# Attention summed by parts: running products turned, values replaced by differences of neighbouring values

## The chip, the cores and the metric

The kernel runs on one core of a Trainium2 chip. The metric is the device time of one execution in microseconds (us); the time before is 2548.67 us, the median of three runs (2547.68 to 2550.94). The engines are named as the profile names them: PE multiplies matrices and transposes (PEld is its weight load, which runs beside it), DVE is the vector engine, ACT the engine of activations and copies, POOL the general-purpose engine, SP the queue that issues most transfers. SBUF is the memory on the core, PSUM the accumulators that PE writes.

## The reference, cut to what matters

One decoder layer over 2048 tokens of width 1024: a projection, a token mixer made of a gated part and a stick-breaking attention, cross-attention over 256 memory tokens, and a mixture of experts. The change touches the stick-breaking attention and the very end, where the final norm scales each token.

```python
def stick_breaking_attention(q, k, v):
    """A[t,s] = beta[t,s] * prod_{s<j<t} (1 - beta[t,j]), s < t."""
    ...
        z = jnp.einsum('bhqd,bhkd->bhqk', qi, kh).astype(jnp.float32) * scale
        strict = key_pos[None, :] < q_pos[:, None]
        log_1mb = jnp.where(strict, jax.nn.log_sigmoid(-z), 0.0)
        after = lax.cumsum(log_1mb, axis=3, reverse=True) - log_1mb
        a = jnp.where(strict, jnp.exp(jax.nn.log_sigmoid(z) + after), 0.0)
        return jnp.einsum('bhqk,bhkd->bhqd', a.astype(vh.dtype), vh)
```

There are 8 heads of 64 channels. With left[s] the product of (1 - beta) over all keys from s up to the query, the weight of key s is left[s+1] - left[s], and the output is the sum over s of that weight times v[s]. The same sum can be written with left[s] times (v[s-1] - v[s]), and a term for the key next to the diagonal, where left is 1.

## The kernel before

Heads are taken in 4 pairs; the two heads of a pair are the two sides of the work, in the two halves of the 64-channel operands. For each pair there are 16 tiles of 128 queries; a tile goes through the keys in chunks of 512, from the chunk with its diagonal (of which it takes 128, 256, 384 or 512 keys) down to chunk 0. A unit is one pair, tile, chunk and side: 320 units, in the list `units`; the first chunk of a tile is called its head. Tiles 0 to 3 need chunk 0 alone, tiles 4 to 7 chunks 1 and 0, and so on.

`attend_stick` writes one instruction stream for each engine, tied by semaphores:

- PE, in steps of two units: the scores of units n and n+1 (`scores`, L747, with a mask for a head, L753), the turn of the two units four back (`turn_pair`, L765), the gather of the two units six back (`gather_values`, L779). The scores of a unit go into one of four PSUM slots.
- ACT: the sigmoid of -z, in place in PSUM (`leave`, L799); the copy of what was turned into SBUF (`copy_turned`, L807); the copy of a finished tile's output (`put_out`, L813).
- DVE: the running product from the diagonal backwards, one scan per unit, from PSUM to the row `left` in SBUF (`scan`, L838). A second operand, `any_row`, is passed over.
- POOL: the difference of neighbouring entries of `left`, which is the weight (L704), in one of eight buffers.
- SP: the loads. For the next pair it issues keys and values of chunk 0 when the pair begins, queries and keys as the last tiles let go of them, and at the end of the pair the values of chunks 3, 2 and 1, each when its last gather is done (L621).

The waits that tie these are

```python
wait_past(pe, scanned, n + 2 - SLOTS)   # scores: the slot's scan two steps back
pe.wait_ge(weight_done, unit + 1)       # turn: POOL's difference
pe.wait_ge(loads.v_loaded[c], 16 * (pair + 1))  # first gather of a chunk in a pair
```

The values of chunk 0 have two buffers (`v_first`), those of chunks 1 to 3 one each (`v_other`).

The end is written in `Finish` and in `run_experts`. 16 tiles of the result so far are loaded, squared on ACT (`square`, L2154), their means taken on DVE (`mean`, L2162), rooted on POOL (`root`, L2168), scaled on DVE (`scale`, L2173) and stored, in groups of four tiles. Rows that belong to late blocks of experts are fetched and added apart (`again`, L2157) and stored by their row numbers (L2195).

Of the kernel before, what the change touches and what calls it, by code (L numbers as in the profile page):

```python
# [585 lines left out]
class StickLoads:  # L586
# [15 lines left out]
    def other_chunks(self, s):  # L602
        self.k_other = s.sbuf("k_other", [P, self.chunks - 1, 2, BANK], F32R)
        self.v_other = s.sbuf("v_other", [P, self.chunks - 1, self.per, 2 * self.head_dim])

# [3 lines left out]
    def values(self, pair, c):  # L609
        return self.v_other[:, c - 1] if c else self.v_first[:, pair % 2]  # L610

# [22 lines left out]
def attend_stick(nc, within, qt, kt, v, loads, out_loads, ident, rows_of, above, yb_t):  # L634
# [19 lines left out]
    SLOTS, W_SLOTS, T_SLOTS, LEFTS = 4, 8, 6, 4  # L654
# [4 lines left out]
    with ExitStack() as stack:  # L659
# [4 lines left out]
        left = s.sbuf("left", [P, LEFTS, tokens + 1])  # L664
        weight = s.sbuf("weight", [P, W_SLOTS, BANK])
# [5 lines left out]
        left_set = s.sem("left_set")  # L671
        z_done, leave_done, scanned, weight_done = (s.sem(n) for n in ("z_done", "leave_done", "scanned", "weight_done"))
# [16 lines left out]
        with nc.Block() as block:  # L689
            @block.gpsimd  # L690
            def _(pool):
                nc.gpsimd.memset(left[:, :, P::P], 1.0).then_inc(left_set, 1)
                nc.gpsimd.memset(any_row[:], 1.0).then_inc(left_set, 1)
                pool.wait_ge(left_set, 2)
                for n, (pair, i, c, side, keys, head_of_tile, _) in enumerate(units):
                    if pair and i < LEFTS // 2 and head_of_tile and side == 0:
                        pool.wait_ge(weight_done, n)
                        nc.gpsimd.memset(left[:, 2 * i:2 * i + 2, (i + 1) * P::P], 1.0).then_inc(left_set, 1)
                        pool.wait_ge(left_set, 2 + (pair - 1) * (LEFTS // 2) + i + 1)
# [1913 lines left out]
```

## Time and profile before

| | |
|---|---|
| time, median of 3 runs | 2548.67 us (2547.68 to 2550.94) |
| profiled execution, and its span | 2550.09 us, 2548.2 us |
| PE, PEld | 2436.3 us (96%), 2024.1 us (79%) |
| DVE, ACT, POOL | 1435.3 us (56%), 1186.4 us (47%), 548.8 us (22%) |
| scans, L838, of 512 keys not at a head | 192, 1270 ns each |
| subtractions, L704 | 320, 911 ns each over all sizes |
| sigmoids, L799 | 320, 536 ns each |
| copies of what was turned, L807 | 320, 531 ns each |

The span is what the profile covers; the profiled execution's own time is 1.9 us more. Busy times are sums over an engine's instructions. A row of the timeline gives the start and the length of a run of like instructions; a wait shows in square brackets with what ended it. The attention stage takes some 381 of the 2548 us; most of the rest is matrix products of the projection and the experts, which the change leaves as they are.

### The profile page before, as it was taken

To read this page: it belongs to the slowest core of one execution; us is meant where nothing else is said; L and a number is where in the kernel's file an instruction comes from. 1 tells how busy PE (TensorE), PEld (TensorE's weight loads), DVE (VectorE), ACT (ScalarE), POOL (GpSimd) and SP (SyncE) were. 2 spreads that over 40 slices of the span, in tenths; PEclk is the share of its full clock that TensorE was granted. 3 is DMA by queue.
4 is the path that set the end of the run, shared out by engine and by line. 5 is a ranking of instruction groups with operands and counts; after the bars stand their busy time and mean duration, and the time that the engine had idled before them with its cause. 6 is when DMAs were issued, how large, how long until landed. Compare 5 with 4: busy or idle time off the path is not lost. (4 is left out here: it accounts for less than half of the span.)

```text
span 2548.2 us, 46051 instructions
## 1 busy us (share of the span) xinstructions
PE 2436.3 (96%) x15690; PEld 2024.1 (79%) x15691; DVE 1435.3 (56%) x1843; ACT 1186.4 (47%) x2115; POOL 548.8 (22%) x654
## 2 busy tenths in 40 slices
PE   9999999999999999999999999799999999999992
PEld 7888888777777788887888888688877888888882
DVE  5221344598898844444343434758988655565654
ACT  5221211387887611233232321447877645465643
POOL 1000011377777400000000000012222211112112
PEclk9999999999999999999999999899999999999996
DMA  7443322304210143423232322549999765586758
GB/s 264 149 149 117 107 87 112 100 31 175 76 36 23 50 158 104 190 63 98 92 116 91 106 84 91 193 150 386 388 380 364 259 229 204 192 289 202 282 176 307
DMA packets 146480, 424.76 MB, mean 167 GB/s; under 512 B 22602, under 2 KB 31306, under 8 KB 145328
## 3 DMA queue, kind: packets, MB, share of 16 engines
q1 hardware_dynamic: 131952, 387.93, 41.3%
q0 software_dynamic: 14400, 35.05, 5.7%
q8 instruction: 89, 1.46, 0.2%
q14 instruction: 39, 0.32, 0.0%
HBM read 339.65 MB, written 100.66 MB: 173 GB/s over the span
## 5 line engine op out<-in xcount | busy, mean ns | idle before, releaser
L1899 DVE TENSOR_TENSOR moe_w_lo<-moe_w_lo_raw,moe_w_hi (+1 forms) x256 | 298.5, 1221 | 61.1 <-ACT moe_w_hi L1895 55.4
L704 POOL TENSOR_TENSOR stick_weight<-stick_left 128x512 f32<-128x512 f32 (+3 forms) x320 | 288.5, 911 | 87.1 <-DVE stick_left L838 71.3
L1895 ACT CAST moe_w_hi<-moe_w_lo_raw (+1 forms) x256 | 255.3, 1052 | 51.5 <-DMA moe_w_lo_raw<-in_w 26.1
L838 DVE TENSOR_TENSOR_SCAN stick_left<-stick_z_ps,stick_left,stick_any_row 128x512 f32<-128x512 f32 x192 | 236.1, 1270 | 28.4 <-ACT stick_z_ps L799 26.7
L799 ACT ACTIVATE stick_z_ps<-stick_z_ps 128x512 f32<-128x512 f32 (+3 forms) x320 | 168.2, 536 | 62.5 <-PE stick_z_ps L747 45.9
L77 PE MATMUL exp_g_ps<-moe_w_hi,exp_x_hi 128*128 x376 | 151.7, 404 | 11.1 <-DVE exp_x_lo L2429 11.1
L807 ACT COPY stick_weight_t<-stick_t_ps 128x512 f32<-128x512 f32 (+3 forms) x320 | 152.0, 531 | 12.9 <-PE stick_t_ps L765 11.8
L77 PE MATMUL proj_z_ps<-proj_w_hi,proj_h_hi 128*128 128x512 f32 x384 | 151.8, 395 | 2.5 <-DVE proj_h_lo L411 2.5
L2453 DVE TENSOR_TENSOR moe_w_lo<-moe_w_lo_raw,moe_w_hi 128x1024 f32 (+1 forms) x128 | 148.2, 1221 | 8.8 <-ACT moe_w_hi L2409 8.8
L77 PE MATMUL exp_y_ps<-moe_w_hi,exp_h_hi 128*128 128x512 f32 x376 | 150.4, 400 | 2.3 <-DVE exp_h_lo L2449 2.3
L79 PE MATMUL proj_z_ps<-proj_w_hi,proj_h_lo 128*128 128x512 f32 x384 | 150.1, 391 | 0.0
L78 PE MATMUL proj_z_ps<-proj_w_lo,proj_h_hi 128*128 128x512 f32 x384 | 150.0, 391 | 0.0
L79 PE MATMUL exp_g_ps<-moe_w_hi,exp_x_lo 128*128 x376 | 147.5, 392 | 0.0
L78 PE MATMUL exp_g_ps<-moe_w_lo,exp_x_hi 128*128 x376 | 147.1, 391 | 0.0
L79 PE MATMUL exp_y_ps<-moe_w_hi,exp_h_lo 128*128 128x512 f32 x376 | 147.0, 391 | 0.0
L78 PE MATMUL exp_y_ps<-moe_w_lo,exp_h_hi 128*128 x376 | 146.7, 390 | 0.0
L79 PE MATMUL exp_u_ps<-moe_w_hi,exp_x_lo 128*128 x376 | 146.6, 390 | 0.0
L77 PE MATMUL exp_u_ps<-moe_w_hi,exp_x_hi 128*128 x376 | 146.3, 389 | 0.0
L78 PE MATMUL exp_u_ps<-moe_w_lo,exp_x_hi 128*128 x376 | 146.3, 389 | 0.0
L2409 ACT CAST moe_w_hi<-moe_w_lo_raw 128x1024 fp32r (+1 forms) x128 | 127.0, 1066 | 3.9 <-DMA moe_w_lo_raw<-in_w 3.9
L2375 ACT CAST exp_x_hi<-exp_x_ps 128x512 fp32r<-128x512 f32 x96 | 51.5, 588 | 152.3 <-PE exp_x_ps L2485 152.3
L2400 ACT ACTIVATE exp_y<-exp_y_ps,all_slot_gates 128x512 f32<-128x512 f32 x94 | 59.6, 687 | 128.6 <-PE exp_y_ps L79 122.9
(318 smaller groups left out, 5646.8 us busy)
## 6 DMA issues: line engine op xcount, KB each, us to landing
moe_w_lo_raw<-in_w SPq DMA_DIRECT2D x384, 512.0 KB, 12.9
proj_w_lo_raw<-in_w_in SPq DMA_DIRECT2D x40, 256.0 KB, 6.3
proj_xs<-in_x SPq DMA_DIRECT2D x16, 512.0 KB, 4.5
qt_scratch<-proj_qk_out SPq DMA_DIRECT2D x16, 512.0 KB, 2.9
kt_scratch<-proj_qk_out SPq DMA_DIRECT2D x16, 512.0 KB, 2.8
mix_q<-qt_scratch SPq DMA_DIRECT2D x16, 512.0 KB, 5.5
mix_out_xs<-in_x SPq DMA_DIRECT2D x16, 512.0 KB, 4.4
x_scratch<-mix_out_xs SPq DMA_DIRECT2D x16, 512.0 KB, 3.0
```

Of the source, the lines that this page charges most:

```text
L77: pe.matmul(out, left_hi, right_hi, start=first, stop=False)
L78: pe.matmul(out, left_hi, right_lo, start=False, stop=False)
L79: return pe.matmul(out, left_lo, right_hi, start=False, stop=last)
L704: nc.gpsimd.tensor_tensor(weight[:, n % W_SLOTS, 0:keys], row[:, c * BANK + 1:c * BANK + keys + 1], row[:, c * BANK:c * BANK + keys], ALU. ...
L799: nc.scalar.activation(z, z, ACT.Sigmoid, scale=-1.0).then_inc(leave_done, 1)
L807: last = nc.scalar.copy(kept(n, half, blocks), turned(half, blocks))
L838: nc.vector.tensor_tensor_scan(row[:, c * BANK:c * BANK + keys][:, ::-1], back, any_row[:, 0:keys], start, ALU.mult, ALU.bypass).then_inc( ...
L1895: nc.scalar.copy(self.w13_hi[:, self.w13_at(e, i)], self.w13_raw[:, self.w13_at(e, i)]).then_inc(self.w13_cut, 1)
L1899: ops.tensor_tensor(self.w13_lo[:, self.w13_at(e, i)], self.w13_raw[:, self.w13_at(e, i)], as_f32(self.w13_hi[:, self.w13_at(e, i)]), ALU. ...
L2400: last = nc.scalar.activation(y_sb[:, part * BANK:(part + 1) * BANK], y_ps[:, part * BANK:(part + 1) * BANK], ACT.Copy, scale=slot_gates[: ...
L2409: nc.scalar.copy(w2_hi[:, i], w2_raw[:, w2_at(e, i)]).then_inc(w2_cut, 1)
L2453: nc.vector.tensor_tensor(w2_lo[:, w2_at(e, i)], w2_raw[:, w2_at(e, i)], as_f32(w2_hi[:, i]), ALU.subtract).then_inc(w2_ready, 1)
```

## The change

The running product itself is turned and multiplied, and the values are replaced by differences. POOL no longer touches the units. For each pair and chunk it copies the values with the last row of every 128 set to zero (a select, L735, into `edges`), and subtracts from that copy (L739) and from the values, in place (L740), the values shifted by one row (`v_above`, which SP loads from memory once more). A head's last 128 keys are gathered with the edges, all else with the values. The output gets its sign back where it is copied out. `v_above` has one buffer for chunk 0 and one for chunks 1, 2 and 3 together, so each load into it waits for the cut of what it held. The list `turns` gives the order of the cuts: chunks 0, 1, 2, 3 in the first pair, 0, 3, 2, 1 in the others.

The sigmoid writes one of four buffers in SBUF, and the scan reads from there; scores wait for the sigmoid, turns for the scan.

At the end, ACT squares eight tiles instead of four before it scales the last block's product, DVE scales the first group before the second group's mean instead of after it, and POOL takes the second root before it fetches the late rows.

```diff
+    def turns(self, pairs):
+        return [(0, c) for c in range(self.chunks)] + [(pair, c) for pair in range(1, pairs) for c in [0, *range(self.chunks - 1, 0, -1)]]
...
+    def load_above(self, sp, v, pair, c):
+        d, cut = self.head_dim, slice(2 * pair * self.head_dim, 2 * (pair + 1) * self.head_dim)
+        if c:
+            sp.dma_start(self.above(c), v[c * BANK - 1:(c + 1) * BANK - 1, cut].rearrange("(n p) d -> p n d", p=P)
+                         ).then_inc(self.above_loaded[1], 16)
+        else:
+            sp.dma_start(self.above(c)[1:P, 0], v[0:P - 1, cut]).then_inc(self.above_loaded[0], 16)
+            sp.dma_start(self.above(c)[:, 1:self.per], v[P - 1:BANK - 1, cut].rearrange("(n p) d -> p n d", p=P)
+                         ).then_inc(self.above_loaded[0], 16)
...
+        def wait_cut(engine, pair, c):
+            engine.wait_ge(edge_cut, turns.index((pair, c)) + 1)
+            engine.wait_ge(v_cut, turns.index((pair, c)) + 1)
+
+        def load_above(sp, pair, c):
+            same = [of for of in turns[:turns.index((pair, c))] if (of[1] == 0) == (c == 0)]
+            if same:
+                wait_cut(sp, *same[-1])
+            loads.load_above(sp, v, pair, c)
...
-                    pool.wait_ge(scanned, n + 1)
-                    if n >= W_SLOTS:
-                        pool.wait_ge(t_done, (n - W_SLOTS) // 2 + 1)
-                    row = left[:, (2 * i + side) % LEFTS]
-                    nc.gpsimd.tensor_tensor(weight[:, n % W_SLOTS, 0:keys], row[:, c * BANK + 1:c * BANK + keys + 1],
-                                            row[:, c * BANK:c * BANK + keys], ALU.subtract).then_inc(weight_done, 1)
+                for at, (pair, c) in enumerate(turns):
+                    pool.wait_ge(loads.v_loaded[c], 16 * (pair + 1))
+                    nc.gpsimd.affine_select(out=loads.edges(pair, c), in_=loads.values(pair, c), compare_op=ALU.not_equal, fill=0.0,
+                                            base=1 - P, pattern=[[0, per], [0, 2 * head_dim]], channel_multiplier=1).then_inc(edge_set, 1)
+                    pool.wait_ge(edge_set, at + 1)
+                    pool.wait_ge(loads.above_loaded[1 if c else 0], loads.above_count(pairs, pair, c))
+                    nc.gpsimd.tensor_tensor(loads.edges(pair, c), loads.edges(pair, c), loads.above(c), ALU.subtract).then_inc(edge_cut, 1)
+                    nc.gpsimd.tensor_tensor(loads.values(pair, c), loads.values(pair, c), loads.above(c), ALU.subtract).then_inc(v_cut, 1)
...
+                load_above(sp, 0, 0)
                 for c in range(1, chunks):
                     loads.load_k(sp, kt, 0, c)
                     loads.load_q(sp, qt, 0, c)
                     loads.load_v(sp, v, 0, c)
+                for c in range(1, chunks):
+                    load_above(sp, 0, c)
...
-                    wait_past(pe, scanned, n + 2 - SLOTS)
+                    wait_past(pe, leave_done, n + 2 - SLOTS)
...
-                        pe.wait_ge(weight_done, unit + 1)
+                        pe.wait_ge(scanned, unit + 1)
...
-                            pe.wait_ge(loads.v_loaded[c], 16 * (pair + 1))
+                            wait_cut(pe, pair, c)
...
-                    nc.scalar.activation(z, z, ACT.Sigmoid, scale=-1.0).then_inc(leave_done, 1)
+                    wait_past(act, scanned, n + 1 - K_SLOTS)
+                    nc.scalar.activation(kept_share[:, n % K_SLOTS, 0:keys], z, ACT.Sigmoid, scale=-1.0).then_inc(leave_done, 1)
...
-                    back = z_ps[:, n % SLOTS, 0:keys][:, ::-1]
+                    back = kept_share[:, n % K_SLOTS, 0:keys][:, ::-1]
...
                 finish.mean(nc, dve, 0)
-                for g in range(1, groups):
+                finish.scale(nc, dve, 0)
+                finish.mean(nc, dve, 1)
+                for g in range(2, groups):
```

What SP has in a row at the end of the first pair, before: chunk 0 of the next pair, then queries and keys, then the three values, the last of which is followed by the weights of the stage behind (`mix_out_gains`).

```order
L616 DMA mix_k_first<-kt_scratch 128x2x512 [waits mix_v_loaded0,mix_k_loaded0]
L621 DMA mix_v_first<-v_scratch 128x4x128
L625 DMA mix_q<-qt_scratch 128x2x512 [waits stick_z_done] x3
L616 DMA stick_k_other<-kt_scratch 128x2x512 [waits stick_z_done] x3
L625 DMA mix_q<-qt_scratch 128x2x512 [waits stick_z_done]
L621 DMA stick_v_other<-v_scratch 128x4x128 [waits stick_av_done] x3
L1002 DMA mix_out_gains<-in_out_norm_b 128x4x1 [waits mix_y_stored1,mix_y_stored0,stick_av_done]
```

The same place on SP now, from the values of chunk 0 on:

```order
L648 DMA mix_v_first<-v_scratch 128x4x128
L635 DMA stick_v_above<-v_scratch 127x128 [waits stick_v_cut,stick_edge_cut]
L636 DMA stick_v_above<-v_scratch 128x3x128
L652 DMA mix_q<-qt_scratch 128x2x512 [waits stick_z_done] x3
L643 DMA stick_k_other<-kt_scratch 128x2x512 [waits stick_z_done] x3
L652 DMA mix_q<-qt_scratch 128x2x512 [waits stick_z_done]
L648 DMA stick_v_other<-v_scratch 128x4x128 [waits stick_av_done]
L632 DMA stick_v_above<-v_scratch 128x4x128 [waits stick_v_cut,stick_edge_cut]
L648 DMA stick_v_other<-v_scratch 128x4x128 [waits stick_av_done]
L632 DMA stick_v_above<-v_scratch 128x4x128 [waits stick_v_cut,stick_edge_cut]
L648 DMA stick_v_other<-v_scratch 128x4x128 [waits stick_av_done]
L632 DMA stick_v_above<-v_scratch 128x4x128 [waits stick_v_cut,stick_edge_cut]
```

Behind each load of values stands a load of the shifted copy, which waits for the two cuts of the chunk before it.

POOL's rows at the start of the stage, before: one subtraction per unit, each waiting for a scan.

```order
L692 MEMSET stick_left 128x4x16
L693 MEMSET stick_any_row 128x512
L704 TENSOR_TENSOR stick_weight<-stick_left 128x128 [waits stick_scanned,stick_left_set]
L704 TENSOR_TENSOR stick_weight<-stick_left 128x128 [waits stick_scanned]
L704 TENSOR_TENSOR stick_weight<-stick_left 128x256 [waits stick_scanned] x2
L704 TENSOR_TENSOR stick_weight<-stick_left 128x384 [waits stick_scanned] x2
```

POOL's rows at the start of the stage now: a select and two subtractions per chunk (chunk 0 and chunk 1 are shown), 48 instructions in all.

```order
L730 MEMSET stick_any_row 128x512
L731 MEMSET stick_v_above 1x128
L735 AFFINE_SELECT stick_e_first<-mix_v_first 128x512 [waits mix_v_loaded0,stick_row_set]
L739 TENSOR_TENSOR stick_e_first<-stick_e_first,stick_v_above 128x512 [waits stick_above_loaded0,stick_edge_set]
L740 TENSOR_TENSOR mix_v_first<-mix_v_first,stick_v_above 128x512
L735 AFFINE_SELECT stick_e_other<-stick_v_other 128x512 [waits mix_v_loaded1]
L739 TENSOR_TENSOR stick_e_other<-stick_e_other,stick_v_above 128x512 [waits stick_above_loaded1,stick_edge_set]
L740 TENSOR_TENSOR stick_v_other<-stick_v_other,stick_v_above 128x512
```

The waits on scans are gone from POOL; in their place stand waits for loads.

## Rows read from the trace of the kernel before

**Rows 1.** Windows: us, busy time and instructions per engine, granted clock, DMA share, GB/s.

```profile
484.00:865.00 381.00, 364.25 (x5569) 290.76 (x5569) 331.32 (x320) 304.10 (x706) 290.14 (x329) 0.99 0.22 72
...
486.00:496.00 10.00, 9.32 (x86) 7.06 (x88) 6.42 (x10) 4.98 (x15) 6.43 (x10) 0.50 1.03 316
```

**Rows 2.** Timeline, a full step: start us, us, engine, line, operation, out<-in, count.

```profile
644.94 0.53 PEld L747 LDWEIGHTS stick_z_ps<-stick_k_other,mix_q 64*128 64x128 f32 x6 [0.17 <-DVE stick_left L838]
...
645.52 0.74 PEld L765 LDWEIGHTS stick_t_ps<-all_ident,stick_weight 64*128 64x128 f32 x16
...
646.33 0.85 PEld L779 LDWEIGHTS stick_o_ps<-stick_weight_t,stick_v_other 128*64 128x64 f32 x16
...
648.04 6.03 DVE L838 TENSOR_TENSOR_SCAN stick_left<-stick_z_ps,stick_left,stick_any_row 128x512 f32<-128x512 f32 x5 [0.20 <-ACT stick_z_ps L799]
```

**Rows 3.** Timeline of PEld, tiles 0 to 4 of pair 2.

```profile
670.95 0.41 PEld L747 LDWEIGHTS stick_z_ps<-mix_k_first,mix_q 64*128 64x128 f32 x6 [0.17 <-issue]
...
671.41 0.60 PEld L765 LDWEIGHTS stick_t_ps<-all_ident,stick_weight 64*128 64x128 f32 x16
...
672.08 0.85 PEld L779 LDWEIGHTS stick_o_ps<-stick_weight_t,stick_v_other 128*64 128x64 f32 x16
...
675.69 0.47 PEld L747 LDWEIGHTS stick_z_ps<-mix_k_first,mix_q 64*128 64x128 f32 x6 [0.17 <-issue]
...
676.39 0.20 PEld L765 LDWEIGHTS stick_t_ps<-all_ident,stick_weight 64*128 64x128 f32 x4
...
676.66 0.85 PEld L779 LDWEIGHTS stick_o_ps<-stick_weight_t,mix_v_first 128*64 128x64 f32 x16
...
677.68 0.53 PEld L747 LDWEIGHTS stick_z_ps<-mix_k_first,mix_q 64*128 64x128 f32 x6 [0.17 <-issue]
...
678.56 0.33 PEld L765 LDWEIGHTS stick_t_ps<-all_ident,stick_weight 64*128 64x128 f32 x8
...
678.96 0.20 PEld L779 LDWEIGHTS stick_o_ps<-stick_weight_t,mix_v_first 128*64 128x64 f32 x4
...
679.33 0.41 PEld L747 LDWEIGHTS stick_z_ps<-stick_k_other,mix_q 64*128 64x128 f32 x6 [0.17 <-issue]
...
688.18 0.20 PEld L779 LDWEIGHTS stick_o_ps<-stick_weight_t,stick_v_other 128*64 128x64 f32 x4
```

**Rows 4.** DMA issues at 577.5, 671.1, 764.7, 582.2: KB, us to landing.

```profile
stick_v_other<-v_scratch SPq DMA_DIRECT2D x1, 256.0 KB, 4.7
...
stick_v_other<-v_scratch SPq DMA_DIRECT2D x1, 256.0 KB, 4.0
...
stick_v_other<-v_scratch SPq DMA_DIRECT2D x1, 256.0 KB, 6.4
...
stick_v_other<-v_scratch SPq DMA_DIRECT2D x1, 256.0 KB, 2.7
```

**Rows 5.** L419's spread; then groups: busy, mean ns; second row from 281.2:281.5.

```profile
L419 DVE TENSOR_TENSOR proj_w_lo<-proj_w_lo_raw,proj_w_hi x40: 676/687/1125, 8.6 to 285.1; 128x512 fp32r<-128x512 f32 x40
...
L419 DVE TENSOR_TENSOR proj_w_lo<-proj_w_lo_raw,proj_w_hi 128x512 fp32r<-128x512 f32 x1 | 1.1, 1125 | 0.0
...
L305 POOL TENSOR_SCALAR_AFFINE_SELECT proj_ws_raw<-proj_ws_raw 128x512 f32<-128x512 f32 x1 | 1.1, 1134 | 97.8 <-DMA proj_ws_raw<-in_w_spatial 97.8
...
L704 POOL TENSOR_TENSOR stick_weight<-stick_left 128x512 f32<-128x512 f32 x224 | 232.8, 1039 | 78.3 <-DVE stick_left L838 63.8
```

**Rows 6.** DMA issue at 490.2 and PEld timeline: chunk 1 of pair 0.

```profile
stick_v_other<-v_scratch SPq DMA_DIRECT2D x1, 256.0 KB, 10.0
...
501.00 0.20 PEld L779 LDWEIGHTS stick_o_ps<-stick_weight_t,stick_v_other 128*64 128x64 f32 x4
```

**Rows 7.** End: DMA issue at 2498.0, chain of waits, window.

```profile
exp_end_x<-x_scratch SPq DMA_DIRECT2D x1, 512.0 KB, 19.6
...
2512.86 4.77 DVE all_end_hi L2173 x4
...
2518.00:2538.00 20.00, 0.00 (x0) 0.00 (x0) 19.20 (x19) 6.61 (x12) 6.91 (x4) 0.50 0.91 365
```

More of the change, by code:

```diff
@@ L604, in other_chunks @@
         self.v_other = s.sbuf("v_other", [P, self.chunks - 1, self.per, 2 * self.head_dim])
+        self.e_first = s.sbuf("e_first", [P, 2, self.per, 2 * self.head_dim])
+        self.e_other = s.sbuf("e_other", [P, self.chunks - 1, self.per, 2 * self.head_dim])
+        self.v_above = s.sbuf("v_above", [P, 2, self.per, 2 * self.head_dim])
+        self.above_loaded = [s.sem(f"above_loaded{i}") for i in range(2)]
     def keys(self, pair, c):
@@ L691, in _ @@
             def _(pool):
[L692 to L699, printed above, removed]
[L700 to L705 removed]
+                nc.gpsimd.memset(any_row[:], 1.0).then_inc(row_set, 1)
+                nc.gpsimd.memset(loads.above(0)[0:1, 0], 0.0).then_inc(row_set, 1)
+                pool.wait_ge(row_set, 2)
+                for at, (pair, c) in enumerate(turns):
[6 more added lines that the diff above has]
+                    nc.gpsimd.tensor_tensor(loads.values(pair, c), loads.values(pair, c), loads.above(c), ALU.subtract).then_inc(v_cut, 1)
             @block.sync
             def _(sp):
+                load_above(sp, 0, 0)
                 for c in range(1, chunks):
@@ L761, in turn_pair @@
                     for unit in (n, n + 1):
-                        pe.wait_ge(weight_done, unit + 1)
-                        for b in range(units[n][4] // P):
+                        pe.wait_ge(scanned, unit + 1)
+                        _, i, c, side, keys, _, _ = units[unit]
+                        for b in range(keys // P):
+                            at = c * BANK + b * P
                             for half, cut in enumerate(halves):
-                                last = nc.tensor.transpose(t_ps[:, half, unit % 2, b], weight[cut, unit % W_SLOTS, b * P:(b + 1) * P], ident[cut, cut])
+                                last = nc.tensor.transpose(t_ps[:, half, unit % 2, b], left[cut, (2 * i + side) % LEFTS, at:at + P], ident[cut, cut])
                     last.then_inc(t_done, 1)
@@ L778, in gather_values @@
                             cut = slice(side * head_dim, (side + 1) * head_dim)
-                            last = nc.tensor.matmul(o_ps[cut, i % 2, 0:P], loads.values(pair, c)[:, b, cut], weight_t[:, (n + side) % T_SLOTS, b],
+                            known = loads.edges(pair, c) if head_of_tile and b == blocks - 1 else loads.values(pair, c)
+                            last = nc.tensor.matmul(o_ps[cut, i % 2, 0:P], known[:, b, cut], weight_t[:, (n + side) % T_SLOTS, b],
                                                     start=head_of_tile and b == 0, stop=end_of_tile and b == blocks - 1)
@@ L812, in put_out @@
                     act.wait_ge(av_done, past(n))
-                    nc.scalar.copy(yb_t[:, pair, i * P:(i + 1) * P], o_ps[:, i % 2, 0:P]).then_inc(o_out, 1)
+                    nc.scalar.activation(yb_t[:, pair, i * P:(i + 1) * P], o_ps[:, i % 2, 0:P], ACT.Copy, scale=-1.0).then_inc(o_out, 1)
                 for n in range(n_units + OUT_AT):
@@ L2349, in _ @@
                 pool.sem_inc(y_free, 1)
+                finish.root(nc, pool, half, 1)
                 finish.fetch(nc, 2, finish.late, 1)
-                for g in range(1, len(finish.groups())):
+                for g in range(2, len(finish.groups())):
                     finish.root(nc, pool, half, g)
```

28 lines of the change are left out of this document (19 added, 9 removed).

## The prediction, made before the changed kernel was run

> **What bounds the kernel now.** I read the page first (TensorE busy 96% of the span), then a table of windows for the one stage that the change rewrites, then the timeline of that stage step by step, the issues of its transfers, and the end's chain of waits. The attention stage lasts 381 us, from 484 to 865, and its clock is full but for a stretch near the start [rows 1]. PE's and DVE's busy times there (364 and 331 us) overstate what is needed, since their instructions overlap their neighbours; so I count pieces. A PE step handles two units: scores, then a turn for the units two steps back, then a gather for those three steps back. From the start of one piece to the start of the next, a full step takes 645.52 − 644.94 = 0.58 for the scores and 646.33 − 645.52 = 0.81 for the turn [rows 2], and 677.68 − 676.66 = 1.02 for the gather [rows 3]: 2.41 us. DVE's five scans in 6.03 us [rows 2] are 1.21 each, 2.41 for two: the two engines are level in full steps. Head steps (64 of 160) are shorter on PE: scores of 128 keys 0.46, of 384 0.70, of 512 with mask 0.88; turns of 4 instructions 0.27, of 8 0.40, of 16 behind a head's scores 0.67; a gather of 4 takes 0.37 [rows 3]. Between these by straight lines: scores of 256 keys 0.58, a turn of 12 0.53, gathers of 8 and 12 0.59 and 0.81.
>
> Over the stage: scores 16 × (0.46 + 0.58 + 0.70 + 0.88) + 96 × 0.58 = 97.6; turns 16 × (0.27 + 0.40 + 0.53) + 112 × 0.67 + 96 × 0.14 (what a turn takes more behind full scores) = 107.7; gathers 16 × (0.37 + 0.59 + 0.81) + 112 × 1.02 = 142.6. Together 347.9, so PE stands idle or slow for 33.1 of 381 us [rows 1]. The wait named where it does is mostly the chain scan, subtraction on POOL, turn.
>
> **The change part by part.** *Units.* 320 subtractions leave POOL, a turn waits for the scan alone, and scores wait for the sigmoid instead of the scan. That removes 1.04 us [rows 5] from the way of each pair of units to its turn, and frees a score slot a scan earlier. DVE keeps its 320 scans. With DVE at 2.41 for a pair and PE at 2.41 for a full step, and slack on DVE's side at each tile's head, I take PE as the bound and give it the pieces' sum. Of the 33.1 idle us, those ahead of the first gather of chunk 1 (at 501.0 [rows 6], 17.0 after the stage's start) belong to loads: the pieces up to there sum to 10.7, so 6.3 stay. Removed: 33.1 − 6.3 = **−26.8** (bounds 0, if DVE becomes the limit everywhere, and −33.1).
>
> *Start.* The values are now differences, cut on POOL by a select and two subtractions per chunk of 512 keys, from a second copy of the values loaded one row higher. The chunk-1 values, issued at 490.2, land 10.0 later, at 500.2 [rows 6], while the chip moves 316 GB/s [rows 1]. SP now issues 256 KB of the shifted copy ahead of them, and another 256 KB that chunk 1 needs behind: 0.83 each at that rate, 501.9. Two subtractions of 1.04 [rows 5] and 0.8 of waiting (below) end at 504.8, against 501.0: **+3.8** (bounds +3.0 without the waiting, +5.4 with a whole scan of 1.2 before each subtraction).
>
> *Pair changes, three of them.* The order matters: values of chunks 3, 2, 1 are loaded and cut in that order, each shifted copy goes into one buffer that is free only when the chunk before has been cut, and SP waits for that cut before it issues the load. Chunk 1, cut last, is the first that PE needs. Counted from the issue of chunk 3's values (671.1 in pair 2), the pieces to the first chunk-1 gather are 4.8 of scores, 4.4 of turns and 5.9 of gathers, 15.1 from 670.95, so 15.0 from the issue; before, it came at 688.18, 17.1 after [rows 3]. The chain: the values land L = 4.7, 4.0 and 6.4 after issue [rows 4]; a select, 1.1 [rows 5]; three times two subtractions, 6.2; twice a load, which takes 2.7 where it runs undisturbed [rows 4], 5.4. That is L + 12.7 on free engines. What SP holds queued behind its waiting load is the other values and, at the first change, the next stage's weights; only the values are missed.
>
> POOL is not free. The select L305 ran beside DVE's L419, which has two operands in SBUF, and the one L419 instruction that met it took 1125 ns where the median of forty is 687 [rows 5]; L704 ran beside scans with one PSUM operand at a steady 1039. The changed scan has two SBUF operands. So I let a POOL instruction wait for the scan under way. With 0.8 per pair of subtractions (about two thirds of a scan) the chain is L + 15.1: later than the need by 4.8, 4.1, 6.5, together **+15.4**. Bounds: with no waiting +2.4, +1.7, +4.1 = 8.2; with a whole 1.2 before each of the seven instructions, L + 21.1, 33.4.
>
> The Trainium skill (SBUF — State Buffer, "SBUF: two separate sides") says the pair of ports that DVE and GpSimd share is an exclusive lock, taken for the whole of an instruction by whichever starts first, when DVE reads two SBUF operands. By that rule POOL's wait is at most what is left of one scan, and each POOL instruction costs DVE its whole length in turn; the one row of L419 agrees (+438 ns), and no run so far shows it for a scan.
>
> *DVE held up by POOL.* Where PE does not wait for a cut, three POOL instructions still hold DVE for some 3.1 us, and DVE leads by about 1 (estimate; the engines are level). Four such places, the last chunk of the start and the next pair's chunk 0 three times: 4 × 2 = **+8** (0 to 16).
>
> *Clock.* Near the start the granted clock is half for 10 us [rows 1] after a stretch of waiting. The four new waits of about 4 to 6 us could each bring such a stretch; I take **+4** (0 to 20, 5 each if all do: half of 10 us).
>
> *Scan and sigmoid.* Which memory the sigmoid writes and the scan reads I cost at nothing; put_out's scale likewise.
>
> *End.* Eight squares on ACT come before the last block's scaling, and DVE's four scalings of group 0, 4.77 us in the chain of waits, move ahead of the other group's mean [rows 7]. But from 2518 to 2538 the queues are 0.91 busy [rows 7], so stores can be at most 0.09 × 20 = 1.8 earlier, and the last of the inputs lands only at 2517.6 [rows 7]. I take **−0.5** (0 to −1.8).
>
> Sum: −26.8 + 3.8 + 15.4 + 8 + 4 − 0.5 = **+3.9**. The profiled execution took 2550.1, 1.4 above the median of the runs, 2548.7; so 2554.0 for a like execution and **2552.6** for the median: no change that matters, a large gain eaten by four new waits.
>
> **The rivals.** *A, no lock.* A scan that reads two SBUF operands may not hold POOL up (it reads a constant row; L419 is another operation). Then −26.8 + 3.0 + 8.2 + 2 (two clock stretches fewer) − 0.5 = −14.1: **2534.6**. For it: POOL's 1039 beside 320 scans; against it: L419's 1125.
>
> *B, slower: every POOL instruction waits a whole scan.* DVE is busy nearly without a gap in full steps, and if the next scan always wins, a cut takes 3.6 us more. The place is the three pair changes, the price 33.4 there and 5.4 at the start: −26.8 + 5.4 + 33.4 + 8 + 4 − 0.5 = +23.5, **2572.2**. It decides from 0.95 us of waiting in a chunk's cut on: nine cuts lie on that path, and with w in each the forecast's sum is −3.3 + 9w, +5.2 there. For it: DVE's five scans without a gap; against it: POOL then is first in line when a scan ends.
>
> *C, the chain of the end is paid back in full* by some reordering of stores, 4.8, with all else as forecast: −0.4, **2548.3**. Against it: queues 0.91 busy.
>
> *D, the change does not do what it says in the steady state:* DVE, delayed at heads, remains the bound and half of the 26.8 stays: about 2566. It stands on the same side as B.
>
> **How the numbers follow.** Forecast 0.34 (own range 2545 to 2560), A 0.30, B 0.14, C 0.07, D 0.15. Some 0.2% (5 us) is what a measurement can tell from no change: 2543.6 to 2553.8. Faster: A's 0.29 and 0.03 of the forecast's lower end, 0.32. Slower: B and D, 0.29, and 0.13 of the forecast's upper end, 0.42. The rest, 0.26, is no change. The range 2535 to 2567 leaves out half of A's lower part and B.
>
> **What would show it.** Scores should wait for ACT, never for a scan; full steps should be 2.41 apart. The first gathers of chunk 1 should start about 504.8 and 19 to 21 after the issue of chunk 3's values, with the subtractions named as what ended PE's wait, and the shifted loads issued one after the other some 5 to 6 apart. POOL's two subtractions should last longer than 1039, or have gaps that end with scans; scans that meet them should take about 2.2. The forecast is wrong if the waits at the pair changes sum to under 8 or over 30, if full steps stay above 2.5, or if half-clock stretches appear after each wait. The last store should land within 2 us of where it did relative to its loads.

## The result, and the profile after

The changed kernel takes 2565.35 us (median of 4 runs, 2561.9 to 2566.54) where the one before takes 2548.18 in the same comparison: ratio 1.0063, 95% interval 1.0046 to 1.0081. It is slower by 17 us. The forecast was 2552.6, no change that matters; the range, 2535 to 2567, held the time. The profiled execution has a span of 2564.8, 16.6 above before's.

The waits of TensorE in the attention stage say at once where the time went. First the kernel before, then the changed one; columns: who waited for whom, us in total, times, longest.

```profile
PE stick_z_ps L747 <- DVE stick_left L838: 11.9, 28, 1.0
PE stick_t_ps L765 <- POOL stick_weight L704: 0.5, 1, 0.5
```

```profile
PE stick_o_ps L822 <- POOL stick_v_other L740: 19.9, 4, 6.9
PE stick_t_ps L807 <- DVE stick_left L882: 7.4, 11, 1.6
PE stick_o_ps L822 <- POOL mix_v_first L740: 5.0, 1, 5.0
```

Before, scores waited for scans, 28 times and never over 1.0 us; turns waited for POOL once, 0.5 us. Both waits are gone. In their place gathers (`stick_o_ps`) wait five times for the last subtraction of a cut, up to 6.9 us, and turns wait for scans that are late.

The next lines are POOL's timeline of the changed kernel in the start of pair 3; the columns are start, length, line, operation, and in brackets the idle time before it and what ended it.

```profile
784.09 1.12 POOL L735 TENSOR_SCALAR_AFFINE_SELECT stick_e_other<-stick_v_other 128x512 f32<-128x512 f32 x1 [72.75 <-DMA stick_v_other<-v_scratch]
785.30 1.83 POOL L739 TENSOR_TENSOR stick_e_other<-stick_e_other,stick_v_above 128x512 f32<-128x512 f32 x1
787.09 1.92 POOL L740 TENSOR_TENSOR stick_v_other<-stick_v_other,stick_v_above 128x512 f32<-128x512 f32 x1
788.96 1.55 POOL L735 TENSOR_SCALAR_AFFINE_SELECT stick_e_other<-stick_v_other 128x512 f32<-128x512 f32 x1
792.20 2.27 POOL L739 TENSOR_TENSOR stick_e_other<-stick_e_other,stick_v_above 128x512 f32<-128x512 f32 x1 [1.68 <-DMA stick_v_above<-v_scratch]
794.44 2.18 POOL L740 TENSOR_TENSOR stick_v_other<-stick_v_other,stick_v_above 128x512 f32<-128x512 f32 x1
796.58 1.02 POOL L735 TENSOR_SCALAR_AFFINE_SELECT stick_e_other<-stick_v_other 128x512 f32<-128x512 f32 x1
799.75 1.80 POOL L739 TENSOR_TENSOR stick_e_other<-stick_e_other,stick_v_above 128x512 f32<-128x512 f32 x1 [2.15 <-DMA stick_v_above<-v_scratch]
801.51 1.26 POOL L740 TENSOR_TENSOR stick_v_other<-stick_v_other,stick_v_above 128x512 f32<-128x512 f32 x1
```

This is the chain of the prediction, row by row. The cuts of chunks 3, 2 and 1 follow one another; between two of them lies a load, for which POOL stands idle (a select for the next chunk fits in). The cut of chunk 1, which PE needs first, ends at 802.77. PE's weight loads at that place:

```profile
795.25 0.75 PEld L807 LDWEIGHTS stick_t_ps<-all_ident,stick_left 64*128 64x128 f32 x16
802.99 0.33 PEld L822 LDWEIGHTS stick_o_ps<-stick_weight_t,stick_e_other 128*64 128x64 f32 x4 [7.00 <-issue]
```

PE starts the first chunk-1 gather at 802.99, 23.6 us after the values of chunk 3 were issued at 779.4; in the kernel before it came 17.1 after [rows 3]. A wait of this kind has an echo in the clock. The windows of the wait, of what follows it, and of what comes next (granted clock: third number from the end):

```profile
797.00:803.00 6.00, 0.00 (x0) 0.01 (x1) 3.49 (x4) 0.92 (x3) 3.62 (x3) 0.66 0.15 44
803.00:808.00 5.00, 4.98 (x40) 3.89 (x42) 1.91 (x2) 1.47 (x4) 0.00 (x0) 0.50 0.01 3
808.00:814.00 6.00, 6.00 (x90) 4.57 (x86) 3.78 (x4) 4.42 (x10) 0.00 (x0) 0.91 0.01 3
```

PE did nothing for 6 us, and for 5 us after it works at 0.50, the lower of the two levels: 2.5 us of work lost (5 us times the share that was not granted). The 5 us behind the other two pair changes look alike:

```profile
607.00:612.00 5.00, 5.00 (x44) 3.74 (x44) 1.92 (x2) 1.47 (x4) 0.00 (x0) 0.58 1.04 420
705.00:710.00 5.00, 5.00 (x42) 3.84 (x40) 3.04 (x3) 1.47 (x4) 3.08 (x3) 0.50 0.40 132
```

By the same working they lose 2.1 and 2.5 us, 7.1 with the one above.

### The profile page after: what moved, and what is told of

The parts are those of the page before. It is cut to its first block and busy times, and to the rows that moved or that the text cites. A ratio compares the mean times of both kernels' runs of the same rounds, so it can differ in the third digit from the quotient of the medians.

```text
span 2564.8 us, 45842 instructions
## 1 busy us (share of the span) xinstructions
PE 2437.8 (95%) x15690; PEld 2026.3 (79%) x15691; DVE 1459.2 (57%) x1843; ACT 1184.9 (46%) x2115; POOL 330.7 (13%) x376
## 5 line engine op out<-in xcount | busy, mean ns | idle before, releaser
L882 DVE TENSOR_TENSOR_SCAN stick_left<-stick_kept_share,stick_left,stick_any_row 128x512 f32<-128x512 f32 x192 | 239.9, 1297 | 16.6 <-ACT stick_kept_share L843 15.3
L843 ACT ACTIVATE stick_kept_share<-stick_z_ps 128x512 f32<-128x512 f32 (+3 forms) x320 | 171.2, 551 | 83.7 <-PE stick_z_ps L787 42.1
L882 DVE TENSOR_TENSOR_SCAN stick_left<-stick_kept_share,stick_any_row 128x128 f32<-128x128 f32 (+3 forms) x128 | 121.4, 982 | 25.4 <-ACT stick_kept_share L843 19.4
```

The source lines that it names most:

```text
L843: nc.scalar.activation(kept_share[:, n % K_SLOTS, 0:keys], z, ACT.Sigmoid, scale=-1.0).then_inc(leave_done, 1)
L882: nc.vector.tensor_tensor_scan(row[:, c * BANK:c * BANK + keys][:, ::-1], back, any_row[:, 0:keys], start, ALU.mult, ALU.bypass).then_inc( ...
```

## The experiments

Times stand against the kernel before on the same chip. "Stage" is from the first scores to the start of the last gather instruction, in PE's timeline: 379.7 us before, 398.7 in the changed kernel.

### The units alone, without cuts

```diff
         def load_above(sp, pair, c):
+            return
...
-                for at, (pair, c) in enumerate(turns):
+                for at, (pair, c) in enumerate([]):
...
-                            wait_cut(pe, pair, c)
+                            pe.wait_ge(loads.v_loaded[c], 16 * (pair + 1))
...
-                            known = loads.edges(pair, c) if head_of_tile and b == blocks - 1 else loads.values(pair, c)
+                            known = loads.values(pair, c)
```

> The changed kernel without the second copy of the values, without select and subtractions: products are gathered with the plain values, so the output is another. What is left is the units' part of the change. Theory (the units gave what was predicted, the waits for cuts took it and more): PE runs at the sum of its pieces but for the loads at the start, the attention stage is near 353 us from its first scores to its last gather instead of 398.7, and the time is 2517 to 2524. Rival (DVE remains the limit in the steady state): stage about 366 and time about 2535.

Measured: 2535.03 us, ratio 0.9950 (0.9933 to 0.9966). The stage takes 354.9 us, as the theory said, 24.8 less than before. The time is higher than the theory's since other values are routed to other experts: TensorE has 384 of each of the experts' products instead of 376, and the lead over the kernel before, 25.4 us at the first of them (1651.22 against 1625.85), is 12.9 at the last. So this kernel's time is read at its stage only. Its whole table of waits within the stage holds one line, `PE stick_z_ps L788 <- issue: 1.6, 1, 1.6`, and its window of the stage shows DVE at 327 of 355 us:

```profile
484.00:839.00 355.00, 352.30 (x5566) 284.89 (x5564) 327.09 (x320) 299.84 (x705) 0.12 (x1) 0.99 0.24 77
```

PE's 352.3 us are the bound. The units' part of the change does what was predicted of it, and the cuts with their loads cost 398.7 − 354.9 = 43.8 us.

### The order of the cuts turned round

```diff
-        return [(0, c) for c in range(self.chunks)] + [(pair, c) for pair in range(1, pairs) for c in [0, *range(self.chunks - 1, 0, -1)]]
+        return [(0, c) for c in range(self.chunks)] + [(pair, c) for pair in range(1, pairs) for c in range(self.chunks)]
...
-                    for c in range(chunks - 1, 0, -1):
+                    for c in range(1, chunks):
                         sp.wait_ge(av_done, past(last_of[(pair, tiles - 1, c)]))
                         loads.load_v(sp, v, pair + 1, c)
                         load_above(sp, pair + 1, c)
```

> The changed kernel with the values of chunks 1, 2, 3 loaded and cut in that order at each pair change, instead of 3, 2, 1. Theory (the first chunk that is needed is cut last, at the end of a chain through one buffer): chunk 1's values go out 4.8 us later than chunk 3's did, land some 4.6 after that, one select and two subtractions under scans take 4.4 to 5, so the cut ends near 14.5 after the step from which the need is 15: PE's wait before the first chunk-1 gather (5.0 to 7.0 us a pair) falls under 1, the half-clock spell behind it goes too, and the time falls by 25 to 30 us, to about 2537. Rival (DVE, held up by POOL's subtractions, is what is late, in whatever order they come): nine subtractions and selects still cost DVE 9 us a pair change, the time falls by no more than 12, to about 2554 or above.

Measured: 2554.27 us, ratio 1.0026 (1.0016 to 1.0036): 11 us less than the change as given, what the rival said. The waits of the stage:

```profile
PE stick_t_ps L807 <- DVE stick_left L882: 13.7, 19, 1.6
PE stick_o_ps L822 <- POOL mix_v_first L740: 5.6, 1, 5.6
PE stick_o_ps L822 <- POOL stick_v_other L740: 4.9, 1, 4.9
```

The two gathers that still wait belong to the start of the stage. At the pair changes no gather waits, but turns now wait for scans, 13.7 us in place of 7.4: the stage is 387.2 us, 32.3 above the one without cuts. The theory had the place right and not the time. The gathers of the pair changes no longer wait, and the half-clock stretches behind them go too (the stage's granted clock is 0.98, in the changed kernel 0.95), yet the time falls by 11 us and not by 25 to 30. The late cut and the late scans lie over one another: while PE waits for a cut DVE catches up, and when the cut comes in time DVE's delay shows instead.

### The sigmoid back in PSUM

```diff
-                    wait_past(pe, leave_done, n + 2 - SLOTS)
+                    wait_past(pe, scanned, n + 2 - SLOTS)
...
-                    wait_past(act, scanned, n + 1 - K_SLOTS)
-                    nc.scalar.activation(kept_share[:, n % K_SLOTS, 0:keys], z, ACT.Sigmoid, scale=-1.0).then_inc(leave_done, 1)
+                    nc.scalar.activation(z, z, ACT.Sigmoid, scale=-1.0).then_inc(leave_done, 1)
...
-                    back = kept_share[:, n % K_SLOTS, 0:keys][:, ::-1]
+                    back = z_ps[:, n % SLOTS, 0:keys][:, ::-1]
```

> The changed kernel with the sigmoid back in PSUM in place, the scan reading from there, and scores waiting for the scan again; the order of the cuts stays 3, 2, 1. Theory (a scan with two SBUF operands and a POOL subtraction exclude one another): POOL's subtractions last 1.04 us again and scans that run beside them 1.2 to 1.3 instead of 2.2; a chunk's cut takes 3.2 instead of 4.4 to 4.9, the wait before the chunk-1 gather falls by about 4 us a pair to 2 to 3; scores that wait for scans give some 5 us back: about 2553. Rival (POOL is slow for another reason, its own start or the loads): subtractions stay at 1.7 to 2.3 us, the pair changes stay as long, and the time is 2565 or more.

Measured: 2563.16 us, ratio 1.0062 (1.0046 to 1.0079), against an expected 2553. One line's spread (ns, least, median, most) for the second subtraction, in the changed kernel and then here:

```profile
L740 POOL TENSOR_TENSOR stick_v_other<-stick_v_other,stick_v_above x12: 1257/1920/2185, 503.5 to 801.5; 128x512 f32<-128x512 f32 x12
```

```profile
L739 POOL TENSOR_TENSOR stick_v_other<-stick_v_other,stick_v_above x12: 1257/1267/1285, 503.3 to 795.4; 128x512 f32<-128x512 f32 x12
```

With one of the scan's operands in PSUM the subtraction takes 1.27 us every time; with both in SBUF it takes from 1.26 to 2.19. So the two engines do hold one another up. But 1.27 is not the 1.04 that I had taken from [rows 5]: that one reads a single tensor at two offsets, this one reads two tensors and writes over one of them. Which of the two makes it longer no run separates. The time hardly fell, for two reasons in the waits of this kernel:

```profile
PE stick_o_ps L821 <- POOL stick_v_other L739: 14.6, 4, 4.1
PE stick_z_ps L786 <- DVE stick_left L880: 12.2, 26, 1.0
```

The chain of cuts and loads still ends some 4 us late at each pair change, and scores wait for scans as they did before.

### One buffer for each chunk's shifted values

On top of the sigmoid in PSUM (which frees the room):

```diff
-        self.v_above = s.sbuf("v_above", [P, 2, self.per, 2 * self.head_dim])
+        self.v_above = s.sbuf("v_above", [P, self.chunks, self.per, 2 * self.head_dim])
...
-        return self.v_above[:, 1 if c else 0]
+        return self.v_above[:, c]
...
-            same = [of for of in turns[:turns.index((pair, c))] if (of[1] == 0) == (c == 0)]
+            same = [of for of in turns[:turns.index((pair, c))] if of[1] == c]
```

> The kernel with the sigmoid in PSUM, the cuts on POOL in the order 3, 2, 1 as in the change, and one buffer of shifted values for each chunk, so that no load waits for a cut. Theory (of the wait at a pair change, the two loads behind cuts are the larger part once POOL holds nothing up): chunk 1's values go out 4.8 us after chunk 3's and its shifted copy right behind; the cuts of 3, 2 and 1 follow one another in 3.2 us each, the last ends some 14 to 15 us after the step from which PE's need is 15; PE's waits of 4 us a pair for cuts fall under 1, the clock's dips behind them go, and the time is 2544 to 2549, as with the order 1, 2, 3 in PSUM. Rival (POOL's order alone makes chunk 1 late): the waits stay over 2.5 us a pair, 2557 or more.

Measured: 2546.87 us, ratio 0.9994 (0.9984 to 1.0003), 16 us under the same kernel with one buffer. The order is still 3, 2, 1; POOL's timeline in the start of pair 1 now has no load between the cuts:

```profile
590.94 1.27 POOL L738 TENSOR_TENSOR stick_v_other<-stick_v_other,stick_v_above 128x512 f32<-128x512 f32 x1
592.16 0.63 POOL L733 TENSOR_SCALAR_AFFINE_SELECT stick_e_other<-stick_v_other 128x512 f32<-128x512 f32 x1
592.88 1.27 POOL L737 TENSOR_TENSOR stick_e_other<-stick_e_other,stick_v_above 128x512 f32<-128x512 f32 x1
594.11 1.28 POOL L738 TENSOR_TENSOR stick_v_other<-stick_v_other,stick_v_above 128x512 f32<-128x512 f32 x1
595.34 0.63 POOL L733 TENSOR_SCALAR_AFFINE_SELECT stick_e_other<-stick_v_other 128x512 f32<-128x512 f32 x1
```

A cut takes 3.2 us from select to select, and no gather waits at a pair change any more; the two that still wait, 3.1 and 2.0 us, belong to the start. Either remedy takes the chain off the path at the pair changes: the order, with the sigmoid in SBUF, or the buffers, with the sigmoid in PSUM. The buffers with the sigmoid in SBUF were not run.

### Chunk 1's shifted copy early at the start

On top of the order 1, 2, 3:

```diff
                     loads.load_v(sp, v, 0, c)
+                    if c == 1:
+                        load_above(sp, 0, c)
-                for c in range(1, chunks):
+                for c in range(2, chunks):
                     load_above(sp, 0, c)
```

> The kernel with the order 1, 2, 3 and, at the start, the shifted copy of chunk 1 issued right behind chunk 1's values instead of behind all chunks' keys, queries and values. Theory: chunk 1's shifted copy lands near 495 instead of 501.9, its cut ends before 500, and PE's first chunk-1 gather, at 505.3 in the changed kernel, comes at or before 501: 3 to 5 us under the kernel with the order alone, about 2533. Rival (the start is held by chunk 0's own cut, at 493.8, and by POOL, so the shift only moves the wait): no difference beyond 1 us.

Measured: 2550.91 us, ratio 1.0012 (1.0003 to 1.0022), 3.4 under the order alone, which is in the theory's 3 to 5; its 2533 counted from a time of the order that was not reached. The first chunk-1 gather comes at 504.1 instead of 507.1, later than the theory's 501: the wait for chunk 0's own cut stays (`PE stick_o_ps L824 <- POOL mix_v_first L740: 5.2, 1, 5.2`).

### Order, early copy and the sigmoid in PSUM together

> The order 1, 2, 3, the early shifted copy of chunk 1, and the sigmoid in PSUM with scores that wait for scans. Theory (the units' gain comes from the score slots that the sigmoid in SBUF frees, not from POOL's step between scan and turn): the waits for cuts go and POOL holds no scan, but each pair keeps the 6 to 7 us that scores waited for scans before: about 2546 to 2550, the same as before. Rival (POOL's step was what cost the units their time): nothing is left to wait for, 2525 to 2532.

The edits are those of the three kernels above. Measured: 2543.91 us, ratio 0.9982 (0.9973 to 0.9992), 2 us under the lower end of the theory and far from the rival. Its waits:

```profile
PE stick_z_ps L788 <- DVE stick_left L882: 14.4, 32, 0.8
PE stick_o_ps L823 <- POOL mix_v_first L739: 2.2, 1, 2.2
```

Here POOL's step between scan and turn is gone and the cuts cost nothing at pair changes, yet the 11.9 us of before's scores waiting for scans are still there (14.4). From the first scores of pair 2 to those of pair 3 it takes 762.48 − 670.45 = 92.0 us, before 93.6 (764.56 − 670.95), the units without cuts 87.5 (746.34 − 658.84). Of the 6.1 us that the change gives a pair, 1.6 come from the step on POOL and 4.5 from the score slot that is free a scan earlier, if the cuts in this kernel cost nothing.

### The sigmoid in SBUF, in the kernel before

```diff
-    SLOTS, W_SLOTS, T_SLOTS, LEFTS = 4, 8, 6, 4
+    SLOTS, W_SLOTS, T_SLOTS, LEFTS = 4, 6, 6, 4
...
+        kept_share = s.sbuf("kept_share", [P, SLOTS, BANK])
...
-                    wait_past(pe, scanned, n + 2 - SLOTS)
+                    wait_past(pe, leave_done, n + 2 - SLOTS)
...
-                    nc.scalar.activation(z, z, ACT.Sigmoid, scale=-1.0).then_inc(leave_done, 1)
+                    wait_past(act, scanned, n + 1 - SLOTS)
+                    nc.scalar.activation(kept_share[:, n % SLOTS, 0:keys], z, ACT.Sigmoid, scale=-1.0).then_inc(leave_done, 1)
...
-                    back = z_ps[:, n % SLOTS, 0:keys][:, ::-1]
+                    back = kept_share[:, n % SLOTS, 0:keys][:, ::-1]
```

> The kernel before with one part of the change alone: the sigmoid writes SBUF, the scan reads it there, scores wait for the sigmoid; POOL keeps its 320 subtractions of neighbours (in six buffers instead of eight, for room). Theory (a POOL instruction that reads SBUF and a scan with two SBUF operands exclude one another): scans and subtractions take turns, 331 us of scans and 288 us of subtractions can no longer lie beside one another, the stage grows from 380 to 560 to 640 us and the time to 2730 to 2810; in the timeline each of the two shows about 2.2 us while it is held. Rival (the two engines can read at once, and what slowed the cuts in the changed kernel was something of the cuts): the stage loses the waits of scores for scans, and the time is 2530 to 2548.

Measured: 2707.17 us, ratio 1.0622 (1.0601 to 1.0644): 158 us slower by where one operand lies. Both engines stretch (groups by form: busy us, mean ns):

```profile
L705 POOL TENSOR_TENSOR stick_weight<-stick_left 128x512 f32<-128x512 f32 x224 | 391.5, 1775 | 32.8 <-DVE stick_left L840 32.8
L840 DVE TENSOR_TENSOR_SCAN stick_left<-stick_kept_share,stick_left,stick_any_row 128x512 f32<-128x512 f32 x192 | 332.5, 1778 | 19.7 <-ACT stick_kept_share L801 19.2
```

The subtraction was 1039 [rows 5], the scan 1270. Two buffers fewer could make an engine wait, which would stand as idle time; what grew is the length of the instructions. Where they alternate without a gap four subtractions take 7.66 us:

```profile
699.69 7.66 POOL L705 TENSOR_TENSOR stick_weight<-stick_left 128x512 f32<-128x512 f32 x4 [1.16 <-DVE stick_left L840]
```

Beside them DVE has four scans in 6.99 us. That is 1.91 us for one scan and one subtraction, between the longer of the two (1.27) and their sum (2.31). The stage, 537.8 us, came below the theory's 560 to 640 for that reason. It also shows why the change had to be made whole: in this design the sigmoid in SBUF, which brings most of the gain, is only to be had when POOL leaves the units.

### The cuts on DVE

On top of the order 1, 2, 3 and the early copy, with a mask column `inner` (0 in the last row of 128, else 1) made once by POOL:

```diff
+                due = {(0, CUT_0): (0, 0)}
+                for pair in range(pairs):
+                    due[(pair, 5)], due[(pair, 7)], due[(pair, 9)] = (pair, 1), (pair, 2), (pair, 3)
+                    if pair + 1 < pairs:
+                        due[(pair, 12)] = (pair + 1, 0)
+
+                def cut(pair, c):
...
+                    nc.vector.scalar_tensor_tensor(out=loads.edges(pair, c), in0=loads.values(pair, c), scalar=inner[:, 0:1], in1=loads.above(c),
+                                                   op0=ALU.mult, op1=ALU.subtract).then_inc(edge_cut, 1)
+                    nc.vector.tensor_tensor(loads.values(pair, c), loads.values(pair, c), loads.above(c), ALU.subtract).then_inc(v_cut, 1)
...
+                    if head_of_tile and side == 0 and (pair, i) in due:
+                        cut(*due[(pair, i)])
                     scan(n)
```

> The order 1, 2, 3 and the early shifted copy, and the cuts on DVE instead of POOL: one instruction for the edges (value times a mask column, minus the shifted value) and one subtraction, placed ahead of the scans of tiles 5, 7, 9 and 12 (and 2 at the start). Theory (POOL's three instructions hold DVE for 3.1 us a chunk; two DVE instructions of 0.69 do the same work): DVE loses 1.4 us a chunk instead of 3.1, some of it in the slack of head steps; against the kernel with POOL's cuts in the same order 10 to 18 us less, 2533 to 2541, faster than both given kernels. Rival (DVE has no slack at all, and the waits for loads now stand in its own queue): within 5 us of the kernel with POOL's cuts, 2546 or more.

Measured: 2535.62 us (2534.08 to 2539.11), ratio 0.9954 (0.9937 to 0.9971): 13 us faster than before, 30 faster than the change as given, and 15 faster than the same order with the cuts on POOL (2550.91), within the theory's 10 to 18. The two instructions of a cut, by form, then the spread of the scans, in the changed kernel and then here, then the waits of the stage:

```profile
L893 DVE SCALAR_TENSOR_TENSOR stick_e_other<-stick_v_other,stick_inner,stick_v_above 128x512 f32<-128x512 f32 x12 | 8.7, 726 | 0.0
L895 DVE TENSOR_TENSOR stick_v_other<-stick_v_other,stick_v_above 128x512 f32<-128x512 f32 x12 | 8.2, 685 | 0.0
```

```profile
L882 DVE TENSOR_TENSOR_SCAN stick_left<-stick_kept_share,stick_left,stick_any_row x192: 1248/1259/2264, 499.5 to 878.8; 128x512 f32<-128x512 f32 x192
```

```profile
L880 DVE TENSOR_TENSOR_SCAN stick_left<-stick_kept_share,stick_left,stick_any_row x192: 1253/1261/1287, 497.0 to 845.0; 128x512 f32<-128x512 f32 x192
```

```profile
PE stick_t_ps L805 <- DVE stick_left L880: 2.9, 8, 0.6
PE stick_o_ps L820 <- DVE stick_v_other L895: 2.1, 4, 0.6
PE stick_o_ps L820 <- DVE mix_v_first L895: 2.0, 1, 2.0
```

A cut costs DVE 1.4 us, and no scan is stretched: 1287 ns at most, where the changed kernel has up to 2264. The stage is 365.7 us. What is left over the units alone, 10.7 us, is 4.6 in the first pair with its start and 2 in each of the others.

### The end alone, on the kernel before

```diff
+                finish.root(nc, pool, half, 1)
                 finish.fetch(nc, 2, finish.late, 1)
-                for g in range(1, len(finish.groups())):
+                for g in range(2, len(finish.groups())):
...
-                    for n in range(4):
+                    for n in range(2 * finish.GROUP):
                         finish.square(nc, act, n)
...
                 finish.mean(nc, dve, 0)
-                for g in range(1, groups):
+                finish.scale(nc, dve, 0)
+                finish.mean(nc, dve, 1)
+                for g in range(2, groups):
```

> The kernel before with the end of the change alone (eight squares early, group 0 scaled ahead of group 1's mean, the second root earlier). Theory (the end is held by its transfers): the first store goes out some 5 us earlier, each store lands 8 to 13 us after its issue instead of 4, the last one lands 0.5 to 1 us earlier; 2547 to 2548.5. Rival (the chain of scalings sets the end): 4.8 us less, 2543.

Measured: 2547.52 us, ratio 0.9996 (0.9987 to 1.0006): no difference that can be told. The issues of the first four stores (KB, median us to landing), before and then here:

```profile
out_x<-all_end_hi SPq DMA_DIRECT2D x4, 512.0 KB, 4.0
```

```profile
out_x<-all_end_hi SPq DMA_DIRECT2D x4, 512.0 KB, 13.0
```

They go out 10 us earlier, counted from the issue of the last input (5.6 us behind it instead of 16.0), and land 9 us later after their issue. The last of these sixteen stores lands 40.9 us behind the issue of the late block's scatter, 41.5 before: 0.6 us.

## Why the prediction was right in part and wrong in its sign

The forecast's sum and the measured one, term by term. Measured terms compare PE's timelines of the kernel before, the changed one and the units alone.

| term | forecast | measured | from |
|---|---|---|---|
| units | −26.8 | −23.3 | stage without cuts, −24.8, less 1.5 that fall in the start |
| start, to the first chunk-1 gather | +3.8 | +4.6 | 21.42 us against 16.86 |
| pair changes, to the first chunk-1 gather | +15.4 | +24.1 | 8.6, 7.0, 8.6 over the units alone |
| DVE held up, and clock | +8, +4 | +13.6 | the rest of the pairs over the units alone: 5.3, 3.4, 2.3, 2.6 |
| end | −0.5 | −0.7 | last store's landing against the late scatter's issue |

The stage's four terms give +19.0, which is 398.7 − 379.7. With the end and 1.5 us that the cross-attention stage gained in this profiled execution (the kernel without cuts does not have them, so I put them down to nothing in the change) it is +16.8; the spans differ by 16.6.

**What held.** PE became the bound with the sum of its pieces; full steps are 2.41 us apart outside the places named. The place and the form of the loss are as told: first gathers of chunk 1 wait for a cut four times, at the pair changes behind a chain of three cuts and two loads. A fifth wait, for chunk 0's cut at the start, was not told. The end is bound by its transfers. The units alone came out as forecast: 381 − 26.8 = 354.2 us by the sum of pieces, 354.9 measured; the gain is 24.8 and not 26.8, since the stage took 379.7 us and not the window's 381, and ended 0.7 above the sum.

**What failed** is the size of one term, the waiting in a cut. The forecast took 0.8 us per pair of subtractions, on top of 1.1 and three times 2 × 1.04. In pair 3 the three cuts take 4.92, 4.42 and 3.02 us (from the rows of POOL's timeline above, the first with its select), 12.4 instead of 9.7. Set into the forecast's formula that is w = (12.4 − 1.1 − 6.2) / 3 = 1.7 us, beyond the 0.95 from which rival B said the change would be slower. Two things went into it. The subtraction alone is 1.27, not 1.04: 0.46 a cut. And POOL was held longer: all six subtractions of pair 3 but the last took 1.80 us or more, 0.53 to 1.00 over 1.27, on average 1.2 a cut where the forecast had 0.8. The loads took 2.9 to 3.0 (2.7 in [rows 4]), with the hand-over another 1 us a pair. So the pair changes cost 9 us more than forecast, and with them went the sign: the forecast said no change, it was 0.63% slower. The chances beside the sum had said more: 0.42 for slower, 0.26 for no change.

Of the named cases it came out between the forecast and B: the pair changes cost 24.1, against 15.4 in the one and 33.4 in the other. What the runs show is the forecast's mechanism, a POOL instruction that waits for what is left of a scan, at a higher price; a whole scan of 1.2 before every instruction, as B had it, was not reached by any of these subtractions. Rival A, no exclusion, is refuted twice (the second subtraction with the scan's operand moved to PSUM, 1.27 at each of twelve; the sigmoid in SBUF before, +158 us). Rival D's time, 2566, is the nearest of all, and that is chance: its mechanism, DVE as the bound in the steady state, is refuted by the stage without cuts, whose waits name no scan. DVE's delay under the cuts becomes the limit only when the order is turned round.

A second term was wrong with less effect, the split of DVE and clock. The prediction named half-clock stretches after each wait as a sign of being wrong, and they are there: 7.1 us behind the pair changes, and 1.7 behind the start's wait for chunk 1 (0.76 granted from 505 to 512). So some 8.8 of the 13.6 us are the clock and up to 4.8 are DVE, where the forecast had 4 and 8. That the two together came near is luck.

**What was not seen.** The forecast priced the late cut and DVE's delay as a sum. The kernel with the order turned round shows that they cover one another: with the cuts in time, 32 of the 43.8 us of cuts remain, 8.3 of them ahead of the first chunk-1 gather of the start (6.0 in the changed kernel). And the wait before was misread: the prediction called it mostly the chain scan, subtraction on POOL, turn, where the kernel before has 11.9 us of scores that wait for scans and 0.5 of turns that wait for POOL. The units' gain is three parts in four the slot. Chunk 0's own cut at the start (PE waits 5.0 us for it, the first gather comes at 493.9 instead of 490.2) stood in no term; it only moved the wait from chunk 1's gather to an earlier one.

The rule weighed in the prediction (the Trainium skill, SBUF — State Buffer, "SBUF: two separate sides": an exclusive lock for a whole instruction, when DVE reads two SBUF operands) agrees with the runs in kind, and they now show it for scans: 2264 ns at most where 1259 is the median. In size they differ: by whole instructions a scan and a subtraction would take 2.31 us in turn, and they take 1.91, so the measured figure is the one to use.

## What to carry to other kernels

Where POOL works beside DVE, look at where both operands of DVE's instruction lie before moving one of them: the same scan, with both operands in SBUF instead of one, stretched both engines. When work is taken out of a loop and put at its turns, walk the chain at the turn in the order in which it is needed, buffers and queue included: what is needed first must be loaded and done first, or have its own buffer. And price waits that lie at one place by an experiment with all of them gone, not by their sum: take one away, and the next one shows.

## What the runs showed of the hardware

- A scan with two SBUF operands and a POOL subtraction that reads SBUF alternate at 1.91 us a pair, where the two alone take 1.27 and 1.04; with one operand of the scan in PSUM neither is stretched (subtractions of the cuts 1.257 to 1.285 us, scans at most 1.284).
- POOL's subtraction of 128 x 512 fp32 takes 1.04 us on one tensor at two offsets and 1.27 on two tensors, one of which it writes over; DVE's of the latter kind takes 0.69, and DVE's form with a mask column 0.73.
- The granted clock fell within 6 us without matrix work (0.66 over them) and was 0.50 for the next 5 us of full work.
